# A fused eight-core transformer layer: the first two tiles of the input projection are accumulated together, and the rope keys are computed as 32 features in four column groups

**Profiler page.** How to read it: one execution, slowest core, us unless ns; L and a number is a source line. 1 busy time by engine, 2 the same in 40 slices (tenths; PEclk the granted TensorE clock), 3 DMA queues, 4 the chain that set the end, 5 groups by cost and what they waited for, 6 DMA issues and landing times. The chain is left out here.

```text
span 831.2 us, 20009 instructions; the slowest of 8 cores (814.4 to 831.2 us)
## 1 busy us (share of the span) xinstructions
PE 727.3 (87%) x8580; PEld 545.9 (66%) x8580; DVE 419.0 (50%) x992; ACT 307.6 (37%) x668; POOL 106.0 (13%) x205
## 2 busy tenths in 40 slices
PE   5967999999999486898998987787989999979996
PEld 1234777788888326787887877676534367779842
DVE  1379448771101253889898987862380033332231
ACT  3454112210200054777767776632332144420101
POOL 8614211121210200000000001000304000000000
PEclk9978999999999797999999999999799999999999
DMA  8930110011031451000000021000669090019550
GB/s 262 341 114 24 51 50 26 26 34 44 25 108 57 133 153 51 2 4 5 3 4 3 4 83 51 4 2 3 229 195 328 28 344 12 1 44 301 216 225 25
DMA packets 16891, 75.14 MB, mean 90 GB/s; under 512 B 1826, under 2 KB 2082, under 8 KB 14500
## 3 DMA queue, kind: packets, MB, share of 16 engines
q1 hardware_dynamic: 16372, 71.90, 26.5%
q10 hardware_dynamic: 432, 1.97, 0.7%
HBM read 71.37 MB, written 2.49 MB: 89 GB/s over the span
## 5 line engine op out<-in xcount | busy, mean ns | idle before, releaser
L393 PE MATMUL in_ps<-h_hi,in_hi 128*128 128x512 f32 (+1 forms) x312 | 80.1, 366 | 8.9 <-ACT h_hi L523 8.9
L393 PE MATMUL in_ps<-h_lo,in_hi 128*128 128x512 f32 (+1 forms) x312 | 79.4, 363 | 3.4 <-POOL h_lo L482 1.7
L393 PE MATMUL in_ps<-h_hi,in_lo 128*128 128x512 f32 (+1 forms) x312 | 78.9, 362 | 0.0
L393 PEld LDWEIGHTS in_ps<-h_hi,in_hi 128*128 128x128 f32 x312 | 52.8, 190 | 19.3 <-ACT h_hi L523 10.2
L393 PEld LDWEIGHTS in_ps<-h_lo,in_hi 128*128 128x128 f32 x312 | 52.3, 190 | 15.2 <-DVE h_lo L426 3.5
L393 PEld LDWEIGHTS in_ps<-h_hi,in_lo 128*128 128x128 f32 x312 | 52.5, 190 | 9.8 <-POOL in_lo L476 0.5
L476 POOL TENSOR_TENSOR in_lo<-in_raw,in_hi 128x1024 fp32r<-128x1024 f32 x13 | 32.0, 2464 | 153.6 <-ACT in_hi L496 153.6
L496 ACT ACTIVATE in_hi<-in_raw 128x1024 fp32r<-128x1024 f32 x13 | 13.8, 1058 | 94.1 <-PE in_ps L393 90.0
L710 PE MATMUL w_ps<-xm,raw 64*64 64x64 f32 x1248 | 44.8, 222 | 3.9 <-DVE xm L1027 3.4
L710 PEld LDWEIGHTS w_ps<-xm,raw 64*64 64x64 f32 x1248 | 40.3, 137 | 6.5 <-DVE xm L1027 6.1
L1733 PE MATMUL gb_ps<-h_own,rk 128*128 128x128 f32 (+1 forms) x352 | 39.7, 275 | 1.1 <-PEq L1895 1.1
(11 more groups left out here) (285 smaller groups left out, 1407.8 us busy)
## 6 DMA issues: line engine op xcount, KB each, us to landing
rk<-w_in_dram SPq DMA_DIRECT2D x22, 512.0 KB, 6.3
wm<-wm_dram SPq DMA_DIRECT2D x8, 1024.0 KB, 19.4
in_raw<-w_in_dram SPq DMA_DIRECT2D x16, 512.0 KB, 3.8
rk<-w_merge_dram SPq DMA_DIRECT2D x3, 2048.0 KB, 11.6
gate_raw<-w_merge_dram SPq DMA_DIRECT2D x3, 2048.0 KB, 13.0
br_w<-w_merge_dram SPq DMA_DIRECT2D x6, 1024.0 KB, 14.1
x_in<-x_dram SPq DMA_DIRECT2D x10, 512.0 KB, 22.4
po_w<-w_out_dram SPq DMA_DIRECT2D x1, 4096.0 KB, 15.7
```

The source lines that it names most:

```text
L393: last = nc.tensor.matmul(out_ps[:, b, a:e], w[:, b, k * P:(k + 1) * P], h[:, k, a:e], start=k == 0 and w is w_hi and h is hi, stop=k == K ...
```

**Timings so far.**

- median of three runs: 826.2 us (826.01 to 827.75)
- the profiled execution: its time: 832.85 us
- the profiled execution: span of the slowest core (core 6): 831.2 us
- spans of the eight cores: 814.4 to 831.2 us
- TensorE busy, share of the span: 727.3 us, 87%
- VectorE, ScalarE, GpSimd busy: 419.0, 307.6, 106.0 us
- DMA in the second of 40 slices of the span (20.8 to 41.6 us): 341 GB/s
- three products of the projection (L393), TensorE: 80.1 + 79.4 + 78.9 us

**Reference program.**

```
h = rms_norm(h_res, g_pre) * (1 + scale) + shift          # scale, shift = silu(c) @ w_mod + b_mod
q_lat, kv_lat, k_rope(32), ..., r, k, v, wd_f, wd_b, ad_f, ad_b, ... = split(h @ w_in)
key = concat[kv latents -> nope keys, apply_rope(k_rope)]  # attention branch, 8 heads
S   = S*w_t - (S kk_t)(kk_t a_t) + v_t k_t                 # recurrent branch, both directions
out = h_res + ada_gate * rms_norm(merge(attention, conv, recurrence) @ w_out)
```

**Change tried.**

1. **Rope keys.** Tile 12 of the projection goes (13 full tiles become 12). Instead `kr_w` (128 KB) is loaded once, and 32 plain float32 matmuls (8 blocks k, 4 quarters q of 320 tokens) multiply its 32 columns with `xt` itself; the four quarters are written to four groups of 32 partitions of one PSUM bank. ScalarE copies the bank and stores 32 rows of 1280 tokens in `kr_scratch`; settle makes the swapped copy by loading halves of 16 rows (12 loads instead of 8).
2. **First two tiles.** `first_two()` does block k for tile 0 and tile 1 before block k + 1. Products with `h_lo` run one block behind. The rope matmuls stand in two lots of 16: in the middle, and behind the last product of tile 0.
3. **Operands.** In project VectorE makes `h_lo` of all eight blocks and `in_lo` of tile 1. `in_hi` of tiles 0 and 1 (ScalarE) and `in_lo` of tile 0 (GpSimd) are made in start. ScalarE makes `h_hi` ahead of `h_own`.
4. **Halo.** It becomes the first of the eleven tiles of start; its turned columns are kept in `keep.halo` and modulated by VectorE in project. `wm` has 5 buffers instead of 6, and the load of the first weight tile goes ahead of token tile 8.

```diff
-T_K, T_V, T_WD, T_AD, T_KV, T_KR, T_R, T_QL, T_F = 0, 4, 8, 9, 10, 12, 13, 17, 20
+T_K, T_V, T_WD, T_AD, T_KV, T_R, T_QL, T_F = 0, 4, 8, 9, 10, 12, 16, 19
...
-    RAWS = 6
+    RAWS = 5
...
+            tokens(NT)
             for t in range(NT):
                 if t < KD:
                     if t >= RAWS:
                         sp.wait_ge(wm_used, t - RAWS + 1)
                     sp.dma_start(wm[:, t % RAWS, :], io["wm"][t * P:(t + 1) * P, 0:2 * D]).then_inc(wm_land[t % RAWS], 16)
+                if t == KD:
+                    sp.dma_start(keep.in_raw[:, 0, :], io["w_in"][0]).then_inc(w_land[0], 16)
                 tokens(t)
-            tokens(NT)
-
-            for b in range(keep.in_raw.shape[1]):
-                sp.dma_start(keep.in_raw[:, b, :], io["w_in"][b]).then_inc(w_land, 16)
-            sp.wait_ge(w_land, 16 * keep.in_raw.shape[1])
+
+            sp.dma_start(keep.in_raw[:, 1, :], io["w_in"][1]).then_inc(w_land[1], 16)
+            sp.dma_start(keep.kr_w[:], io["w_kr"]).then_inc(kr_in, 16)
+            sp.wait_ge(w_land[0], 16)
+            sp.wait_ge(w_land[1], 16)
+            sp.wait_ge(kr_in, 16)
...
+            def weights(b):
+                act.wait_ge(w_land[b], 16)
+                nc.scalar.activation(keep.w_hi[:, b, :], keep.in_raw[:, b, :], ACT.Copy).then_inc(w_hi_done, 1)
...
+                    weights(0)
+            weights(1)
+            turned(NT - 1)
...
+            pool.wait_ge(w_hi_done, 1)
+            nc.gpsimd.tensor_tensor(keep.w_lo[:, 0, :], keep.in_raw[:, 0, :], keep.w_hi[:, 0, :].bitcast(F32), ALU.subtract)
...
+                if i == 1:
+                    dve.wait_ge(halo_mm, 1)
+                    nc.vector.tensor_copy(keep.halo[:], halo_ps).then_inc(halo_done, 1)
+                if i >= 2:
                     turned(t - 1)
...
-
-            dve.wait_ge(tr_done, NT + 1)
-            for k in range(KD):
-                nc.vector.tensor_scalar(keep.h_own[:, k, 0:OWN + 2:OWN + 1], tr_ps[:, NT % 2, 0, 0, 2 * k:2 * k + 2],
-                                        mod[:, 0, KD + k:KD + k + 1], mod[:, 0, k:k + 1], ALU.mult, ALU.add)
+            turned(NT - 1)
...
             pe.wait_ge(id_done, 1)
+            pe.wait_ge(xn_done, 1)
+            for k in range(KD):
+                last = nc.tensor.transpose(halo_ps[:, 2 * k:2 * k + 2], halo_in[:, k * P:(k + 1) * P], ident[0:2, 0:2])
+            last.then_inc(halo_mm, 1)
             pe.wait_ge(silu_done, 2)
...
-            pe.wait_ge(xn_done, NT + 1)
-            pe.wait_ge(x_done[0], NT - 1)
-            for k in range(KD):
-                last = nc.tensor.transpose(tr_ps[:, NT % 2, 0, 0, 2 * k:2 * k + 2], halo_in[:, k * P:(k + 1) * P], ident[0:2, 0:2])
-            last.then_inc(tr_done, 1)
...
+            def products(n, k, w, h):
+                for a, e in pieces_of(NTOK):
+                    last = nc.tensor.matmul(out_ps[:, n % 2, a:e], w[:, n % 2, k * P:(k + 1) * P], h[:, k, a:e],
+                                            start=k == 0 and w is w_hi and h is hi, stop=k == KD - 1 and h is lo)
+                return last
+
             def full(n):
-                if n:
-                    pe.wait_ge(w_lo_done, n + 1)
+                pe.wait_ge(w_lo_done, n - 1)
                 bank_free(n)
-                b = n % 2
                 for k in range(KD):
-                    if n == 0:
-
-                        pe.wait_ge(hi_done, k + 1)
-                        if k == 0:
-                            pe.wait_ge(w_hi_done, 1)
                     for w, h in ((w_hi, hi), (w_lo, hi), (w_hi, lo)):
-                        if n == 0 and k == 0 and w is w_lo:
-                            pe.wait_ge(w_lo_done, 1)
-                        if n == 0 and h is lo:
-                            if k in BY_VECTOR:
-                                pe.wait_ge(lo_dve, BY_VECTOR.index(k) + 1)
-                            else:
-                                pe.wait_ge(lo_pool, BY_POOL.index(k) + 1)
-                        for a, e in pieces_of(NTOK):
-                            last = nc.tensor.matmul(out_ps[:, b, a:e], w[:, b, k * P:(k + 1) * P], h[:, k, a:e],
-                                                    start=k == 0 and w is w_hi and h is hi, stop=k == KD - 1 and h is lo)
+                        last = products(n, k, w, h)
                 last.then_inc(used, 1)
+
+            def rope_keys(part):
+                for k in part:
+                    for q in range(4):
+                        last = nc.tensor.matmul(kr_ps[q * ROPE:(q + 1) * ROPE], kr_w[:, k, :], xt[:, k, q * QUARTER:(q + 1) * QUARTER],
+                                                start=k == 0, stop=k == KD - 1)
+                return last
+
+            def first_two():
+                for k in range(KD):
+                    pe.wait_ge(hi_done, k + 1)
+                    products(0, k, w_hi, hi)
+                    products(0, k, w_lo, hi)
+                    if k == KD - 1:
+                        pe.wait_ge(lo_done, k)
+                        products(0, k - 1, w_hi, lo)
+                        pe.wait_ge(lo_done, k + 1)
+                        products(0, k, w_hi, lo).then_inc(used, 1)
+                        rope_keys(range(KD // 2, KD)).then_inc(kr_mm, 1)
+                    elif k:
+                        pe.wait_ge(lo_done, k)
+                        products(0, k - 1, w_hi, lo)
+                    if k == 0:
+                        pe.wait_ge(second_lo, 1)
+                    products(1, k, w_hi, hi)
+                    products(1, k, w_lo, hi)
+                    if k:
+                        products(1, k - 1, w_hi, lo)
+                    if k == KD // 2:
+                        rope_keys(range(KD // 2))
+                products(1, KD - 1, w_hi, lo).then_inc(used, 1)
...
+                if p == 0:
+                    pe.wait_ge(kr_done, 1)
...
-            for n in range(FULL):
+            first_two()
+            for n in range(2, FULL):
...
-                if k - 1 in BY_VECTOR:
+                if k == 0:
+                    nc.vector.tensor_tensor(w_lo[:, 1, :], raw[:, 1, :], w_hi[:, 1, :].bitcast(F32), ALU.subtract).then_inc(second_lo, 1)
+                else:
                     rest(k - 1)
             rest(KD - 1)
+            for k in range(KD):
+                nc.vector.tensor_scalar(keep.h_own[:, k, 0:OWN + 2:OWN + 1], keep.halo[:, 2 * k:2 * k + 2],
+                                        mod[:, 0, KD + k:KD + k + 1], mod[:, 0, k:k + 1], ALU.mult, ALU.add)
...
         def _(pool):
-            def weights_rest(n):
-                pool.wait_ge(w_hi_done, n + 1)
+            for n in range(2, FULL):
+                pool.wait_ge(w_hi_done, n - 1)
                 nc.gpsimd.tensor_tensor(w_lo[:, n % 2, :], raw[:, n % RAWS, :], w_hi[:, n % 2, :].bitcast(F32),
                                         ALU.subtract).then_inc(w_lo_done, 1)
...
-            weights(0)
             for k in range(KD):
-                if k == KD - 1:
-                    weights(1)
                 act.wait_ge(full_done, k + 1)
+                nc.scalar.activation(hi[:, k, :], xt[:, k, :], ACT.Copy).then_inc(hi_done, 1)
                 nc.scalar.activation(keep.h_own[:, k, 1:OWN + 1], xt[:, k, 0:OWN], ACT.Copy)
-                nc.scalar.activation(hi[:, k, :], xt[:, k, :], ACT.Copy).then_inc(hi_done, 1)
             for n in range(FULL):
 
                 if n + 2 < FULL:
                     weights(n + 2)
+                if n == 0:
+                    act.wait_ge(kr_mm, 1)
+                    nc.scalar.activation(stage[:, 0:QUARTER], kr_ps, ACT.Copy).then_inc(kr_done, 1)
+                    act.wait_ge(kr_done, 1)
+                    for q in range(4):
+                        act.dma_start(io["kr"][:, q * QUARTER:(q + 1) * QUARTER],
+                                      stage[q * ROPE:(q + 1) * ROPE, 0:QUARTER]).then_inc(kr_sent, 16)
                 for p in range(PAIRS):
...
-                sp.dma_start(rot[rows, :], io["lat"][KKV, 0:QUARTER]).then_inc(kr_in, 16)
-                sp.dma_start(swap[rows, :], io["lat"][KKV, 2 * QUARTER:3 * QUARTER, 0:SEQ]).then_inc(kr_in, 16)
+                sp.dma_start(rot[rows, :], io["kr"]).then_inc(kr_in, 16)
+                for i in range(2):
+                    part = slice(q * QUARTER + i * QUARTER // 2, q * QUARTER + (i + 1) * QUARTER // 2)
+                    sp.dma_start(swap[part, :], io["kr"][(1 - i) * QUARTER // 2:(2 - i) * QUARTER // 2, 0:SEQ]).then_inc(kr_in, 16)
...
     quarters = np.concatenate([z[:, s:s + P] for s in range(0, W, P) for z in (ci, cc, cb, gc, gm, gr)], 1)
-    w_in = np.concatenate([k, v, wdf, wdb, adf, adb, kv, rot, rot, swap, swap, r, ql, quarters], 1)
+    w_in = np.concatenate([k, v, wdf, wdb, adf, adb, kv, r, ql, quarters], 1)```

```

(15 more changed lines are left out.)

54 lines of the change are left out of this document (26 added, 28 removed).

**After the run.** Change in run time: -2.5%.

| | before | after |
|---|---|---|
| median of the runs | 827.0 us (826.0 to 829.0) | 808.0 us (807.4 to 808.1) |
| ratio, 95% interval | | 0.9753 (0.9725 to 0.9781) |
| profiled execution: end of the last computing instruction, mean of the eight cores | 818.0 | 798.1 |

What follows compares the result with a forecast made beforehand. Seven stages follow each other with barriers, and TensorE sets project's time. Removed tile 14.1 plus first two tiles 6.0 is 20.1 us; 826.2 - 20.1 = 806.1 us, own range 803 to 809, stated range 801.5 to 812.

Steps and rivals of the forecast that it cites:

- The removed tile: Project: one tile fewer on TensorE's path, 24 triples of 0.587 us, 14.1 us off.
- The first two tiles: Project: operands no longer late for TensorE; tile 2 starts at 95.3 instead of 101.30, 6.0 us off.
- the 13.3 us lost in tile 0: Project before the change: loss put down to TensorE waiting for operands and its 1.2 GHz clock, the latter at least 3.2 us.
- The rope keys: Project: 64 records of 320 columns in four column groups, 5.3 us added, counted within the 6.0 us.
- the lower bound of 4.5: Rope keys in project: all four column groups run at a time, 4.5 us.
- the 3.4 at a time: Rope keys in project: assumed overlap of the four column groups, giving 5.3 us instead of 17.9 in a row.
- The two rivals on it (9.9, 17.9): Rope keys: two at a time, 810.3 us (chance 0.20 together with late operands); one at a time, 818.7 us (0.06).
- The slow clock: Project's first products: TensorE at 1.2 GHz at first costs 2.3 us, a middle between 3.2 and 1.5.
- Start: Start stage: halo work removed and new loads, in_hi and in_lo cancel; 0, with 1.5 us either way.
- Cover of tile 2's weights: Project: 5.0 us of TensorE work covers the 4.0 us weight split; 0, without cover 1 us at most.
- Settle, 0: Settle stage: four more small loads, under 2 us of queue, behind 20 us of cover; no cost.
- The sum: Whole kernel: 14.1 + 6.0 = 20.1 us off, 806.1 us; forecast's chance 0.66.

Runs made afterwards that it cites:

- the table of four kernels: Changed kernel, then with GpSimd making three of eight h_lo, tile by tile, or both: tile 1 drained after 37.8, 38.15, 38.95 and 44.2 us.
- the two cores where it never fell: Cores 3 and 6 of the changed kernel with first weight load later, six unread matmuls ahead of first products, three in start; 804.6 us.
- the nine profiles after: Nine profiles of this study's kernels that share the changed kernel's start; that stage took 56.3 to 57.0 us.

**Why the prediction came out, step by step.**

- **The removed tile, 14.1 us.** Held: the drains of tiles 1 and 11 are 150.61 us apart, 150.6 was forecast.
- **The first two tiles, 6.0 us.** By the drains of tile 1, 44.46 to 37.81, it was 6.7. TensorE has no gap, VectorE's block is 0.81 + 0.41 + 1.48, and it is through at 80.5. That this brings the gain holds, but I gave GpSimd's share too much weight: the table of four kernels shows that interleaving alone would have hidden its slowness. And of the 13.3 us lost in tile 0 the prediction put 3.2 down to the slow clock. That step was wrong: the kernel before drains tile 1 after 41.7 to 41.8 us on every core, however late its clock rises, so the 13.3 were all the pace of the operands. The sum survived because the 3.2 only served as one bound of the next term.
- **The rope keys, 5.3 us: mis-sized.** 4.58, close to the lower bound of 4.5. The step that missed is the 3.4 at a time, taken from two rows of matmuls of 64 and 128 columns; those of 320 columns, in an order that changes the group each time, ran 3.8 at a time. That the tails and the order of the short ones made the difference is likely, but no run tests it. The two rivals on it (9.9, 17.9) fell for this kernel; by the order alone the lots become 6.8 us with pairs and 11.2 with one group after another. The Trainium skill's table (TensorE: Matmul & The Clock Gate, "Measured speedup vs the span model") has 2.38 times for three column tiles; here it was 3.8 for four. The Trainium skill also has a factor of up to four for operands of at most 32 columns (TensorEngine Tiling (Array Packing), "Theoretical Speedup"), and the 3.8 agree with it.
- **The slow clock, 2.3 us.** On the mean of the cores it was 37.61 - 2.49 - 28.18 - 4.58 = 2.4 (from project's start to tile 2, less the first product's start, 48 triples and the rope keys), on core 3 it was 95.94 - 60.21 - 28.18 - 4.58 = 3.0. Not all of this is the clock: on the two cores where it never fell 0.4 are left as well, of which the seams around the two rope lots are a part (0.70 us to the next triple at 81.65 and 93.51, against 0.587). The clock's own part is 35.3 - 33.4 = 1.9. It rose 2.9 to 5.7 us after the first product (5.7 on core 3), where 3 to 7 was said.
- **Start, 0.** Held: 56.7 before, 56.6 as the mean of the nine profiles after. Two terms cancel here, so the number alone says little. Both costs named for it are there, 1.26 us of waiting for token tile 8 (up to 1.5 was said; moving the load gave back 0.9) and 0.63 for the scaling beside GpSimd (up to 2.5), and what pays for them is presumably the halo's end that went, which no run tests by itself. The scaling took 1.38 instead of 0.75, and the small instruction of the run that moved `in_lo` 1.82 instead of 0.17, both started inside GpSimd's. The Trainium skill's rule on the shared ports (SBUF — State Buffer, "SBUF: two separate sides"), that the one of the two engines that starts first keeps them for its whole instruction, agrees with both.
- **Cover of tile 2's weights, 0.** Held, closely. ScalarE starts `in_hi` at 91.39 and GpSimd's `in_lo` ends at 94.90; tile 2 starts at 95.94:

```profile
91.39 1.06 ACT L539 ACTIVATE in_hi<-in_raw 128x1024 fp32r<-128x1024 f32 x1 [14.15 <-PE in_ps L396]
```
```profile
92.52 2.38 POOL L528 TENSOR_TENSOR in_lo<-in_raw,in_hi 128x1024 fp32r<-128x1024 f32 x1 [39.18 <-ACT in_hi L539]
```

- **Settle, 0.** Held, 76.0 and 75.9.

The sum was 20.1 us, and 806.1 came from taking it off 826.2. Measured are 19.0 by the medians, 20.4 by the ratio, and 21.0 in project by the trace. In project the terms came out at 14.1 and 6.7, with the rope keys 0.7 cheaper than forecast. Against the median of 808.0 the forecast is 1.9 us low, of which 0.8 is the median of before, 827.0 instead of 826.2. No term explains the rest: the runs of the kernel before lay between 826.0 and 829.0 in the same session, and the changed kernel's own between 807.0 and 811.0 when it ran again. That the number came so near to the ratio's 20.4 is in part luck.

**What to carry to other kernels.**

Matmuls with few output columns are worth a place in separate column groups, if the instruction order changes the group each time: the same work took 4.6, 6.8 or 11.2 us by the order alone, and at the pace of one group it would be some 17. When two causes make one engine wait (slow operands, too little work beside them), removing either may be enough; run each alone before paying for both. The slow clock cost nothing here while operands set TensorE's pace, and 1.9 us once they no longer did: look at whether the time follows the clock from core to core. And here moving GpSimd's work away from one VectorE instruction gained nothing, because it then lay beside another.

**What the runs showed of the hardware that I had not expected.**

- Float32 matmuls in four full-height column groups ran 3.8 at a time, records of one group 0.269 us apart; the next group's first record started when the group ahead had four records left, not when it was through.
- A very short VectorE instruction is held too: one over 8 columns, 0.17 us alone, took 1.82 us beside GpSimd's subtraction.
- With three more matmuls at the end of start and six ahead of the products, the clock stayed at 2.4 GHz into project on two cores of eight and fell on six, in one execution of one program. Where it stayed up, tile 1 was 1.3 to 2.5 us nearer to the first product than in the changed kernel.
